# Building the slot weights on VectorE instead of ScalarE, and reordering the expert step of a decoder trunk

### What is the reference?

```python
combine = jnp.sum(jax.nn.one_hot(global_idx, N_EXPERTS) * top_w[..., None], axis=-2)
combine = combine * g_p[..., None]
for e in range(N_EXPERTS):                     # 32 experts
    gate, up = jnp.split(z @ w_gate_up[e], 2, axis=-1)          # 1024 -> 2 x 512
    y = y + combine[..., e:e + 1] * ((silu(gate) * up) @ w_down[e])   # 512 -> 1024
return rms_norm(x + y, final_norm_g)
```

### What does the change do?

The function `slot_weights` moves from ScalarE (four small operations: two scaled copies for `fold2` and a copy with accumulation for `comb_slot`) to VectorE (one broadcast product, one reduction), where it runs behind `xeT_lo`. The order within a step also changes on three engines. ScalarE writes `y_hi`, `y_lo` and `hT` one half later. VectorE makes `pick2` before halves 10 and 11 instead of behind them, and the product `h` before half 13 instead of behind it. TensorE does `y_remainder` and both `combine` calls one half later, picks the slots behind half 5 instead of before it, and folds `up` before halves 10 and 11 instead of behind them.

```diff
--- before.py
+++ after.py
@@ -626,16 +626,6 @@
                 act.wait_ge(h_made, count)
                 nc.scalar.activation(hT[:, :, :, 0:SLOTS], h_sb[:, :, :, :], ACT.Copy).then_inc(h_hi, 1)
 
-            def slot_weights(i, par):
-
-                act.wait_ge(put_made, i + 1)
-                parts = put_parts[:, par, 0:8].bitcast(f32).rearrange("p (x k) -> p x k", x=2)
-                for x in range(2):
-                    last = nc.scalar.activation(fold2[:, x, :], fold, ACT.Copy, scale=parts[:, x, 3:4])
-                last.then_inc(fold2_made, 1)
-                nc.scalar.activation(stat[:, 14:20].rearrange("p (x k) -> p x k", x=2), parts[:, :, 0:3], ACT.Copy,
-                                     accum_out=comb_slot[:, par:par + 1]).then_inc(comb_slot_made, 1)
-
             def step(j, r):
 
 
@@ -651,16 +641,15 @@
                 if start:
                     more(4, 5, 6)
                 else:
-                    more(2)
+                    more(2, 3)
                     if not isinstance(j, int):
                         y_out(used)
-                    more(3)
+                    more(4)
                     if not isinstance(j, int):
                         y_out_lo(i - 1)
-                    more(4, 5)
+                    more(5, 6)
                     act.wait_ge(half_used, used)
                     hT_hi(i)
-                    more(6)
                 more(7)
                 act.wait_ge(half_used, used + 4)
                 if not start:
@@ -674,7 +663,6 @@
                 expert_xeT(i + 1, (r + 1) % 2)
                 act.wait_ge(slotted, i + 1)
                 nc.scalar.activation(put_parts[:, r, :], G0[:, 0:8 + T], ACT.Copy).then_inc(put_made, 1)
-                slot_weights(i, r)
                 if start:
                     more(8, 9)
                 else:
@@ -1073,6 +1061,15 @@
                 nc.vector.tensor_tensor(hT[:, :, :, SLOTS:2 * SLOTS], h_sb[:, :, :, :], hT[:, :, :, 0:SLOTS].bitcast(f32),
                                         ALU.subtract).then_inc(h_lo, 1)
 
+            def slot_weights(i, par):
+
+                dve.wait_ge(put_made, i + 1)
+                parts = put_parts[:, par, 0:8].bitcast(f32).rearrange("p (x k) -> p x k", x=2)
+                nc.vector.tensor_tensor(fold2[:, :, :],
+                                        fold.rearrange("p (o s) -> p o s", o=1).to_broadcast([P, 2, SLOTS]),
+                                        parts[:, :, 3:4].to_broadcast([P, 2, SLOTS]), ALU.mult).then_inc(fold2_made, 1)
+                nc.vector.tensor_reduce(comb_slot[:, par:par + 1], parts[:, :, 0:3], AX.XY, ALU.add).then_inc(comb_slot_made, 1)
+
             def y_out_lo(g, bank, done):
 
                 nc.vector.tensor_tensor(y_lo[g][:, :], bank, y_hi[:, g * 512:(g + 1) * 512].bitcast(f32),
@@ -1094,23 +1091,23 @@
                     more(2, 3)
                     more(4, 5, 6, 7, 8)
                 xeT_lo(i + 1, (r + 1) % 2)
+                slot_weights(i, r)
                 if start:
                     more(8)
                 else:
                     hT_lo(i)
                 more(9)
-                if not start:
-                    more(10, 11)
-                dve.wait_ge(slotted, i + 1)
                 make_pick(r, slice(r + 2, r + 3) if first else bass.ds(2 * j + (r + 2), 1))
                 if not start:
-                    more(12, 13)
+                    more(10, 11, 12)
                 dve.wait_ge(silu_made, i + 1)
                 dve.wait_ge(up_folded, i + 1)
                 if not start:
                     dve.wait_ge(h_lo, i)
                 up = G1[:, 0:4 * SLOTS].rearrange("p (f o s) -> p f o s", o=1, s=SLOTS).to_broadcast([P, 4, 2, SLOTS])
                 nc.vector.tensor_tensor(h_sb[:, :, :, :], silu_sb[:, :, :, :], up, ALU.mult).then_inc(h_made, 1)
+                if not start:
+                    more(13)
 
             step(0, 0)
             step(0, 1)
@@ -1388,17 +1385,17 @@
                 if not start:
                     pe.wait_ge(silu_made, i)
                 gate_or_up(j, at_half, 0, r)
+                gate_or_up(j, at_half, 1, r)
                 if not first:
                     y_remainder(i - 1)
-                gate_or_up(j, at_half, 1, r)
+                gate_or_up(j, at_half, 2, r)
                 if not first:
                     pe.wait_ge(put_made, i - 1)
                     pe.wait_ge(y_lo_made, 2 * i - 2)
                     combine(r, (0,))
-                gate_or_up(j, at_half, 2, r)
+                gate_or_up(j, at_half, 3, r)
                 if not first:
                     combine(r, (1,))
-                gate_or_up(j, at_half, 3, r)
                 gather(i + 1, (r + 1) % 2, (0, 1, 2, 3))
                 if not start:
                     pe.wait_ge(h_made, i)
@@ -1406,6 +1403,7 @@
                     pe.wait_ge(loops_made, 1)
                 gate_or_up(j, at_half, 4, r)
                 gather(i + 1, (r + 1) % 2, (4, 5, 6, 7))
+                gate_or_up(j, at_half, 5, r)
 
                 pe.wait_ge(gate_out, i + 1)
                 def picked(t, x):
@@ -1424,7 +1422,6 @@
                         last = mm(G0[:, 8 + t * P:8 + (t + 1) * P], picked(t, x), ident_bf[:, :],
                                   start=(x == 0), stop=(x == 1), skip_group_check=True)
                 last.then_inc(slotted, 1)
-                gate_or_up(j, at_half, 5, r)
                 gate_or_up(j, at_half, 6, r)
                 gate_or_up(j, at_half, 7, r)
 
@@ -1440,13 +1437,14 @@
                     pe.wait_ge(h_lo, i)
                     down(j, at_half, 8, 0)
                     down(j, at_half, 9, 0)
-                    down(j, at_half, 10, 1)
-                    down(j, at_half, 11, 1)
                 pe.wait_ge(up_out, i + 1)
                 for f in range(FF // P):
                     last = mm(G1[:, f * SLOTS:(f + 1) * SLOTS], gu_sb[:, FF + f * P:FF + (f + 1) * P], fold,
                               start=True, stop=True, skip_group_check=True)
                 last.then_inc(up_folded, 1)
+                if not start:
+                    down(j, at_half, 10, 1)
+                    down(j, at_half, 11, 1)
 
             step(0, 0, slice(0, 1))
             step(0, 1, slice(1, 2))
```

### What does the profiler show before the change?

The page is one execution under the profiler, slowest core; times in us unless marked ns, Lnnn a source line. Parts: engine busy times, 40 slices in busy tenths (PEclk is TensorE's granted clock), DMA queues, the critical chain, the costliest instruction groups (busy, mean ns, idle before and its releaser), DMA issues.

```text
span 897.0 us, 14583 instructions
## 1 busy us (share of the span) xinstructions
PE 857.0 (96%) x5764; PEld 760.9 (85%) x5764; DVE 789.7 (88%) x756; ACT 649.1 (72%) x632; POOL 11.0 (1%) x19
## 2 busy tenths in 40 slices
PE   5999999999999899969999999999999999999985
PEld 5999999999899899747788888888888888888864
DVE  5458999999877876677999999999999999999983
ACT  6563435344554474555999999999999999999973
POOL 0110000000000000001000000000000000000000
PEclk9999999999999999979999999999999999999988
DMA  9952545555424269525999999999999999999921
GB/s 380 398 189 95 199 175 188 188 188 188 174 109 177 106 236 373 212 94 202 355 412 429 425 428 430 427 430 429 427 428 430 428 427 428 430 427 429 429 102 47
DMA packets 20146, 270.64 MB, mean 302 GB/s; under 512 B 2192, under 2 KB 2448, under 8 KB 3856
## 3 DMA queue, kind: packets, MB, share of 16 engines
q1 hardware_dynamic: 19696, 268.59, 73.4%
q10 hardware_dynamic: 416, 1.57, 0.5%
HBM read 269.10 MB, written 1.05 MB: 301 GB/s over the span
## 4 chain that ended last, share of the span: by engine, by line
PE 85%; DVE 11%; issue 2%; ACT 1%; DMA 1%; DVEq 0%; SPq 0%; ACTq 0%
PE ps L1342 25%; PE ps L1356 13%; PE ps L1170 9%; PE ps L1172 9%; PE ps L1171 9%; PE ps L1329 5%; PE ps L1366 3%; DVE lo L736 2%; DVE lo L964 2%; DVE conv L823 2%; PE ps L1185 2%; PE ps L1186 2%; PE ps L1187 2%; PE ps L1447 1%; PE ps L1435 1%
## 5 line engine op out<-in xcount | busy, mean ns | idle before, releaser
L964 DVE TENSOR_TENSOR lo<-raw,hi 128x2048 fp32r<-128x2048 f32 x142 | 319.4, 2286 | 4.5 <-ACT hi L582 4.5
L582 ACT ACTIVATE hi<-raw 128x2048 fp32r<-128x2048 f32 x141 | 262.8, 1909 | 15.5 <-PE ps L1342 15.5
L400 ACT ACTIVATE hi<-raw 128x2048 fp32r<-128x2048 f32 x63 | 120.6, 1915 | 63.6 <-PE ps L1172 41.0
L736 DVE TENSOR_TENSOR lo<-raw,hi 128x2048 fp32r<-128x2048 f32 x62 | 141.7, 2289 | 28.1 <-ACT hi L400 26.7
L1170 PE MATMUL ps<-inA,hi 128*128 128x256 f32 x576 | 164.4, 285 | 1.9 <-DVE lo L736 1.1
L1171 PE MATMUL ps<-inA,hi 128*128 128x256 f32 x576 | 163.0, 283 | 0.0
L1172 PE MATMUL ps<-inA,lo 128*128 128x256 f32 x576 | 163.0, 283 | 0.0
L1342 PE MATMUL ps<-hi,xeT 128*128 128x512 f32 x384 | 154.4, 402 | 2.5 <-DVE xeT L1029 1.5
L1342 PE MATMUL ps<-lo,xeT 128*128 128x512 f32 x384 | 150.1, 391 | 0.0
L1170 PEld LDWEIGHTS ps<-inA,hi 128*128 128x128 f32 x576 | 110.5, 192 | 2.8 <-DVE lo L736 2.7
L1171 PEld LDWEIGHTS ps<-inA,hi 128*128 128x128 f32 x576 | 110.5, 192 | 0.1
(11 more groups left out here) (219 smaller groups left out, 1251.3 us busy)
## 6 DMA issues: line engine op xcount, KB each, us to landing
raw<-in_w_experts SPq DMA_DIRECT2D x96, 2048.0 KB, 12.0
raw<-in_w_dense SPq DMA_DIRECT2D x29, 2048.0 KB, 7.7
raw<-in_w_dense SPq DMA_DIRECT2D x2, 1024.0 KB, 8.1
x_sb<-in_x SPq DMA_DIRECT2D x1, 1024.0 KB, 4.9
mem_sb<-in_mem SPq DMA_DIRECT2D x1, 1024.0 KB, 15.4
x_again<-in_x ACTq DMA_DIRECT2D x1, 1024.0 KB, 4.9
out<-x SPq DMA_DIRECT2D x2, 512.0 KB, 2.7
ffn_row<-in_rows ACTq DMA_DIRECT2D x1, 512.0 KB, 7.4
```

The lines of the kernel that those rows point to most:

```text
L400: return nc.scalar.activation(conv_half(hi, N), raw_half(slot, h), ACT.Copy)
L582: nc.scalar.activation(expert_half(hi, N0), raw_flat(slot, k % 2), ACT.Copy).then_inc(hi_made, 1)
L736: nc.vector.tensor_tensor(conv_half(lo, N), raw_half(slot, h), conv_half(hi, N).bitcast(f32), ALU.subtract).then_inc(lo_made, 1)
L964: nc.vector.tensor_tensor(expert_half(lo, N0), raw_flat(expert_slot(m), k % 2), expert_half(hi, N0).bitcast(f32), ALU.subtract).then_inc(l ...
```

### How fast was the old version?

| | |
|---|---|
| time, median of 3 runs | 898.7 us (898.1 to 898.83) |
| profiled execution, its own time | 898.83 us |
| its span | 897.0 us |
| TensorE busy | 857.0 us (96%) |
| VectorE busy | 789.7 us (88%) |
| ScalarE busy | 649.1 us (72%) |
| L964, VectorE remainders, 128 x 2048 | 142 of mean 2286 ns and 48 of mean 2285 ns |
| L582, ScalarE splits, 128 x 2048 | 141 of mean 1909 ns and 48 of mean 1912 ns |

### What was predicted before the run?

VectorE was taken to bound the kernel, full in all 16 steps. 898.7 + 4.3 (two operations) + 1.6 (used-up slack) - 2.0 (end) = 902.6 us, taken as 902.0 for possible savings, range 900.0 to 904.2.

### Did it help?

Change in run time: +0.6%.

The kernel after takes 904.0 us (median of 4 runs, 903.2 to 904.96) against 898.75 us (median of 4 runs, 898.1 to 898.83): the ratio is 1.006, with a 95% interval of 1.0048 to 1.0072. It is slower by about 5.2 us. The span of the profiled execution went from 897.0 to 903.0 us, and this execution's own time is 904.8 us. The four runs after stand in two pairs (903.2 and 903.33, 904.66 and 904.96), and the 24 executions of this kernel on record reach from 903.0 to 906.6 us with a median of 903.6: the slowdown is clear of this scatter, its size is known to about 1 us.

What follows compares the result with a forecast made beforehand.

Steps and rivals of the forecast that it cites:

- VectorE sets the pace, and what is put on it counts in full: Expert stage, 16 steps: VectorE, busy 60.00 of 60 us, paces the 29.23 us step; two added operations lose 4.3 us.
- The price of 0.27 us a step: VectorE, each step: 0.20 us for the 128-column product and 0.07 us for the 6-column sum.
- ScalarE's saving is off the path: ScalarE, each step: four small operations taken out, about 1 us, which does not shorten the path.
- The gap ahead of remainder 8: VectorE, waiting for ScalarE's split of half 8: slack used up, 0.1 us a step allowed, 1.6 us in all.
- the pick: VectorE, each step: made earlier, it lets VectorE reach half 8 about 0.5 us sooner after half 11.
- That TensorE reaches half 1 before its remainder exists: TensorE, each step: in the new order it comes to half 1 before VectorE has made that half's remainder.
- Slack of 0.66 us: ScalarE's split of half 8 ends at 678.39 and VectorE takes it up at 679.05; the new order uses this up.
- The end gives about 2 us back: Kernel end: the last product h comes one remainder earlier, 2.2 us, credited as 2.0 us.
- Up to 1 us saved in the first steps: First steps: the shorter ScalarE queue may save up to 1 us.

### Why was the prediction right, and where it was not?

**The main cause.** VectorE had no gap before the change, so 0.27 us more work for it in each step is 0.27 us more time; and the new order made a gap of another 0.27 us, ahead of VectorE's remainder of half 8 ("remainder 8" for short). TensorE now does y_remainder behind its half 1 and both combines, not only one, behind its half 2. So after the remainders that let it start these halves it is done with half 4 later, and ScalarE's split of half 8, which needs the buffer of half 4, comes later than VectorE wants it. A step of the expert stage went from 29.23 to 29.77 us. With the slot weights moved and nothing else, the step took 29.49 us without a gap (901.4 us, where the kernel before took 897.9 us on the same chip). With the kernel after, but all work on y (y_remainder, both combines, ScalarE's y_hi and y_lo) put back where it had been, it took 29.49 us without a gap too (899.4 against 897.6 us). With the two operations left out and the new order kept, the gap stayed and the step took about 29.48 us (899.3 against 897.9 us). So about half of the loop's loss is the move and half is the order of TensorE's y_remainder and combines. The halves hold for the two changes together: with the new order and the slot weights left on ScalarE, the step took about 30.25 us and the kernel 912.0 us (against 897.6), because the slots come later in the new order, and the weights behind them push ScalarE's split of half 9 back so far that VectorE waits 0.67 us for it.

**VectorE sets the pace, and what is put on it counts in full: right.** TensorE was busy for the whole of the same 60 us too, so the busy shares alone could not tell which of the two set the pace; the run with the move alone does, as 0.27 us more on VectorE made every loop step 0.27 us longer. The price of 0.27 us a step had been worked out from two sizes of operation (1.07 ns a column and 0.06 us fixed). One of the two was misread: 2.24 us for 2048 columns is half of a row that shows two operations together (4.49 us), while their starts are 2.20 us apart; for 128 and 6 columns this changes the sum by less than 0.02 us. The trace has 683.91 to 684.18 for the pair, 0.27 us. The Trainium skill, "VectorE: DVE Perf Modes", section "The TRN2 errata — SBUF-src ops pay a fixed extra latency per instruction", has a table row of 58 cycles plus one per column at 0.96 GHz, which makes 0.19 us for 128 columns and 0.07 us for 6, as an estimate. The trace agrees in the distance between starts (0.20 and 0.07 us). The durations shown are longer (0.28 and 0.15 us), so adding up durations would have given 0.43 us a step.

**ScalarE's saving is off the path: right for the loop.** The slot weights took 0.68 us there in the kernel before (679.62 to 680.30 in one step, from start to start), not the 1 us of the prediction. In the loop the saved time became waiting: ScalarE was busy 54.86 of 60 us instead of 57.31.

**The gap ahead of remainder 8: the right place, the wrong size, and a reason that was half wrong.** The prediction expected VectorE to wait a little for ScalarE's split of half 8 and allowed 0.1 us a step, a size that it did not work out; it was 0.27. This is the step that failed. The 0.17 us too little in each of 14 steps make 2.4 us, more than the 2.0 us by which the kernel came out above the forecast of 902.0. The prediction also blamed the pick, which VectorE now makes earlier. With pick left early and only the work on y put back, there was no gap, so pick has no part in it: it stands between remainders 8 and 13 in either order. That TensorE reaches half 1 before its remainder exists was right. Slack of 0.66 us had been read from one wait (split 8 done at 678.39, remainder 8 started at 679.05). What that could not tell is how long the whole circle is that closes over this wait, a circle being a chain of waits that starts at one operation and comes back to the same operation one step later. This one runs from the remainder of half 1 (made as half 13 of the step before) over TensorE's halves 1 to 4, ScalarE's split of half 8 and VectorE's remainders 8 to 13 back to the remainder of half 1. The change put three things into it: y_remainder (0.46 us), h (0.60 us) and the two new operations (0.27 us). It became 29.77 us long, where VectorE by itself needs 29.50. Without these three it would be 28.44 us, an estimate by subtraction, well under the 29.23 us of the kernel before.

**A second circle lay right behind.** With h alone put back behind remainder 13, or with y_remainder and ScalarE's writing of y put back one half earlier, the step fell only to 29.67 us. In both kernels the chain runs over a second circle, which leaves VectorE at the remainder of half 2 and enters TensorE at half 2; the change had put a combine of 0.93 us into it. Only with y_remainder and both combines put back did the step reach 29.49 us and the time 899.4 us, against 901.61 us with y_remainder alone (on different chips; the kernel before took 897.58 and 897.85 us there).

**The end gives about 2 us back: right in its reason, and in its size within what the runs can tell.** The last h no longer waits for the last remainder: the stretch from remainder 8 to the last h went from 15.41 to 13.49 us, the two new operations included. The next stretch lost 0.49 us of that. Of these, 0.19 us lie between h and TensorE's first down matmul behind it (3.53 us before, 3.72 after), because the last remainder now runs on VectorE between h and its part of hT; in the kernel before, the chain ran over ScalarE's y_hi and TensorE's y_remainder instead. The other 0.30 us lie in the 24 down matmuls (7.05 us before, 7.35 after). In the profiles of all eight kernels these 24 take from 5.71 us (granted clock 1.00) to 7.35 us (0.77), and no run ties that to an edit, so a single pair of profiles does not settle the end to better than about 1 us. Two kernels with the same step of 29.67 us, timed on one chip, give 1.5 us for it: 903.16 us with h behind the last remainder, 901.61 us with h ahead of it and y_remainder one half earlier.

**Up to 1 us saved in the first steps: wrong.** The first steps cost 0.68 us more. Of this, 0.44 us was there before the changed code (xeT at 408.26, now 408.70). The other 0.24 us comes from the slots: behind half 5 they reach ScalarE at 424.40 instead of 422.75, a delay larger than what ScalarE saves. With the slot weights moved and the slots left in place, the remainders there start earlier, at 424.34 instead of 425.78, though xeT had 0.62 us of that lead already; at the third remainder from there the lead is 0.62 us again (431.41 instead of 432.03), so nothing was saved in that kernel either.

**The sum.** The loop's loss is 7.5 us over 14 steps, against the 5.2 us (14 x 0.37) that the forecast had for them (it had charged all 16 steps, 5.9 us in all). The start brought 0.7 us more, and the end 2.2 us less in all (-1.92 + 0.49 - 0.77). The last of these terms was not forecast: behind the last y_lo, TensorE's eight combine matmuls took 3.33 us before and 2.56 us after. In both kernels TensorE had been idle for 2.17 us before the eight. They start about 0.23 us apart at first, with a granted clock of 0.98 before and 1.00 after (the 2.4 GHz level), and then about 0.43 us apart at a granted clock of 0.50 (the 1.2 GHz level), from the third matmul on in the kernel before and from the seventh on in the kernel after. Over the whole stretch the granted clock was 0.68 before and 0.84 after. That is not an effect of the change that any run here isolates, and without it the profiled execution would have been further above the forecast. That the median of 904.0 us still lies in the range of 900.0 to 904.2 is partly luck: two of its four runs (904.66 and 904.96 us) and the profiled execution (904.8 us) lie above it.

### What carries over to other kernels?

Where several engines pass buffers around in a ring, each step has as many lower bounds as there are circles: the fullest engine, and every loop from one engine's output over the others back to it. Before moving a small operation, add up the circles that it enters or leaves, and not only its engine's load and the slack of one wait; and look for the second-longest circle, because it caps what repairing the first can bring. An operation that costs nothing on an engine with idle time costs its full price on one without: here 0.27 us in each of the 14 steps of the loop. In the two steps ahead of the loop VectorE had idle time.

### What was not expected of the hardware?

The time from the start of a VectorE operation to the start of the next in a full queue was 0.08 to 0.09 us less than its shown duration at 2048, 384 and 128 columns alike (2.29 and 2.20, 0.55 and 0.47, 0.28 and 0.20 us), so idle times in brackets understate what is lost by that much.

At the end of the kernel, where the engines take turns, the granted clock differed between two profiled executions by enough to change eight matmuls from 3.33 to 2.56 us. The 24 down matmuls shortly before took from 5.71 to 7.35 us in the profiles of the eight kernels, at granted clocks of 1.00 and 0.77. Differences of 1 us between whole runs can't be put down to the code without a look at the stretch they come from.
